# One stage instead of two: the routing of a product-key layer joined to the multiplication by U rows

## The diff under test

`route_phase` is gone as a stage; its code stands, engine by engine, ahead of that of `rows_phase`, with its buffers in the arena, and the barrier between them falls away. GpSimd loads U rows at once. VectorE and ScalarE split rows 0 and 1 behind column 11 of the routing, and row 2 around the last search. TensorE multiplies rows 0 and 1 (`LEAD`) behind its last scores. Each tile still has 6 rows, numbered 2 higher; the last stretch has 2 rows fewer. The first split of each tile, `cut(0)`, stands ahead of the candidate sums and the first maxima, not behind them. The functions of the routing are the same but for names (`query_high` and `query_low` are the old `cut_high` and `cut_low`).

```diff
+LEAD = 2
+U_FIRST_AT = 5
-ROW_GATE = TT * ROWS_TILE
+ROW_GATE = LEAD + TT * ROWS_TILE
...
             @block.gpsimd
-                for j in range(2):
-                    load(j, j)
+                for r in range(2 + LEAD):
+                    load(r, r % 2)
...
             @block.scalar
-                        r = t * R + j
-                        A.cut_high(act, r + 1, 1 - j % 2, (t * (R // 2) + (j + 1) // 2) * 16 + 16)
+                        r = LEAD + t * R + j
+                        A.cut_high(act, r + 1, 1 - j % 2, (r + 1) // 2 * 16 + 16)
...
-                A.cut_high(act, 0, 0, 16)
+                for turn in range(HC // 2 - 1):
+                    for p in range(2):
+                        c = turn * 2 + p
+                        query_high(c + 2, p, turn * 16 + 16)
+                        copy_q(c + 1, 1 - p)
+                        copy_s(c, p)
+                    if turn == U_FIRST_AT:
+                        A.cut_high(act, 0, 0, 16)
+                        A.cut_high(act, 1, 1, 16)
+                copy_q(HC - 1, 1)
+                copy_s(HC - 2, 0)
+                copy_s(HC - 1, 1)
+                for r in range(LEAD):
+                    if r + 1 >= 2:
+                        A.cut_high(act, r + 1, (r + 1) % 2, (r + 1) // 2 * 16 + 16)
+                    for h in range(2):
+                        A.gelu(act, r, h)
                 tiles(act, tile)
...
             @block.vector
                 def tile(t, at, sparse, first):
                     def cut(j):
-                        A.cut_low(link, t * R + (j + 1), 1 - j % 2)
+                        A.cut_low(link, LEAD + t * R + (j + 1), 1 - j % 2)
...
+                    cut(0)
                     link(dve.tensor_tensor(cand[:, :, :].rearrange("p h (a b) -> p h a b", b=TOPK),
...
                     link.together([dve.max(best[:, h, 0:8], cand[:, h]) for h in heads])
-                    cut(0)
                     settle(dve, settled)
...
-                A.cut_low(link, 0, 0)
+                for turn in range(HC // 2 - 1):
+                    for p in range(2):
+                        query_low(turn * 2 + (p + 2), p)
+                        search(turn * 2 + p, p)
+                    if turn == U_FIRST_AT:
+                        A.cut_low(link, 0, 0)
+                        A.cut_low(link, 1, 1)
+                search(HC - 2, 0)
+                A.cut_low(link, 2, 0)
+                search(HC - 1, 1)
                 for t in range(FEW):
                     tile(t, DT + t, True, False)
...
             @block.tensor
+                query(HC - 1, 1)
+                scores(HC - 2, 0, HC // 2 * 16)
+                scores(HC - 1, 1, HC // 2 * 16)
+                for r in range(LEAD):
+                    for h in range(2):
+                        A.multiply(pe, r, r % 2, h, range(KD))
                 tiles(pe, tile)
```

More of the change, by code:

```diff
@@ L1484 @@
 NBEST = TOPK * TOPK
[L1486 to L1620, removed]
-                    pe.wait_ge(k_in[p], at)
-                    for h in range(2):
-                        pe.wait_ge(q_cp.sem, q_cp.done(c * 2 + h))
-                        pe.wait_ge(s_cp.sem, s_cp.free(c * 2 + h))
-                        for t in range(4):
-                            last = pe.matmul(psc[h][:, t], qT[:, p, (4 * h + t) * P:(4 * h + t + 1) * P], kT[:, p], start=True, stop=True)
-                        last.then_inc(s_mm.sem, 1)
-                query(0, 0)
-                for turn in range(HC // 2 - 1):
-                    for p in range(2):
-                        c = turn * 2 + p
-                        query(c + 1, 1 - p)
-                        scores(c, p, turn * 16 + 16)
-                query(HC - 1, 1)
-                scores(HC - 2, 0, HC // 2 * 16)
-                scores(HC - 1, 1, HC // 2 * 16)
@@ L1694, in __init__ @@
         self.K, self.h2hi, self.h2lo, self.u, self.ahead = keep, h2hi, h2lo, expert_u, ahead
-        self.ur, self.ge = sb("aur", [P, 2, KD, P]), sb("age", [P, 2, HW])
+        self.tag, self.ur = tag, sb("aur", [P, 2, KD, P])
         self.uhi, self.ulo = sb("auhi", [P, 2, KD, P], F32R), sb("aulo", [P, 2, KD, P], F32R)
@@ L1701, in __init__, with products @@
         self.ge_out = [Steps(sem(f"age_out{tag}{h}"), 1, 16) for h in range(2)]
+    def products(self, nc, ctx):
+        self.ge = ctx.enter_context(nc.sbuf_tensor("age" + self.tag, [P, 2, HW], F32))
     def open(self, eng):
@@ L1751, with rows_phase @@
 ITEMS_REST = ITEMS - ITEMS_BEST - ITEMS_GATE
-ROW_GATE = TT * ROWS_TILE
+LEAD = 2
+U_FIRST_AT = 5
+ROW_GATE = LEAD + TT * ROWS_TILE
 ROW_REST = ROW_GATE + TD // 64 * ROWS_BLOCK
 PER_BEST = 1 + 5 * HEADS + 2 + 3 + 6 + 3 + 4 + ROWS_TILE
-def rows_phase(nc, TV, TI, arena, iT, jT, wT, gates, h2hi, h2lo, expert_u, ahead, few, table, keep):
+def rows_phase(nc, arena, iT, jT, wT, gates, h2hi, h2lo, expert_u, ahead, few, table,
+               w_query, sub_keys, nx, scale2, norm_w, shift2, keep):
     K = keep
@@ L1782, in rows_phase @@
         A = Ahead(nc, ctx, sem, K, h2hi, h2lo, expert_u, ahead, "b", NKEYS)
+        with nc.sbuf_tensor("qwhi", [P, 2, KD, P], F32R) as qwhi, nc.sbuf_tensor("qwlo", [P, 2, KD, P], F32R) as qwlo:
+            pass
+        A.products(nc, ctx)
         stage = arena[:, :].rearrange("p (h i t) -> p h i t", h=2, t=BT)
+        room = Arena(arena)
+        TV, TI = room.take(TT, HC, TOPK), room.take(TT, HC, TOPK)
+        qw = room.take(2, KD, P)
+        here = [nx[:, p].rearrange("p (k n) -> p k n", k=KD) for p in range(2)]
+        ffn_w, scale_row, shift_row = room.take(D), room.take(D), room.take(D)
+        sco = room.take(2, TT, NKEYS)
+        s2 = room.take(TT, NKEYS)
+        qT, kT = room.take(2, T), room.take(2, P)
+        tv, tix = room.take(TT, TOPK), room.take(TT, TOPK, kind=U32)
         room = Arena(arena)
@@ L1798, in rows_phase @@
         pg = [ctx.enter_context(nc.psum_tensor(f"gp{i}", [P, G, P], F32)) for i in range(2)]
+        psc = pg
+        pq = [ctx.enter_context(nc.psum_tensor(f"rpq{i}", [P, HALF], F32)) for i in range(2)]
+        rows_in = [sem(f"rows_in{i}") for i in range(3)]
+        w_in, k_in = [sem(f"rw_in{i}") for i in range(2)], [sem(f"rk_in{i}") for i in range(2)]
+        qhi_done, qlo_done = Steps(sem("rhi_done"), 2), Steps(sem("rlo_done"), 2)
+        q_mm, q_cp = Steps(sem("rq_mm"), 4), Steps(sem("rq_cp"), 2)
+        s_mm, s_cp = Steps(sem("rs_mm"), 4), Steps(sem("rs_cp"), 2)
+        top_done = Steps(sem("rtop_done"), 2)
+        r_settled = sem("r_settled")
         pick_done, pick_mm, bm_done, be_done = (sem(n) for n in ("pick_done", "pick_mm", "bm_done", "be_done"))
@@ L1834, in load @@
                     A.load(pool, r, p, r)
-                for j in range(2):
-                    load(j, j)
+                for r in range(2 + LEAD):
+                    load(r, r % 2)
                 for f in range(FEW):
                     for j in range(R):
-                        load(f * R + (j + 2), j % 2)
+                        load(LEAD + f * R + (j + 2), j % 2)
                 pool.wait_ge(index_done, FEW)
@@ L1847, in _ @@
                             few.gather(pool, table, d, h, i)
-                            load(d * R + (FEW * R + i + 2), i % 2)
+                            load(LEAD + d * R + (FEW * R + i + 2), i % 2)
                         for j in range(RING, R):
-                            load(d * R + (FEW * R + j + 2), j % 2)
+                            load(LEAD + d * R + (FEW * R + j + 2), j % 2)
                 def block_rows(turn):
@@ L1876, in _ @@
             def _(sp):
+                for steps in (qhi_done, qlo_done, q_mm, q_cp, s_mm, s_cp, top_done):
+                    steps.open(sp)
+                for p in range(2):
+                    sp.dma_start(kT[:, p], sub_keys[p]).then_inc(k_in[p], 16)
+                for dst, src, landed in zip((scale_row, ffn_w, shift_row), (scale2, norm_w, shift2), rows_in):
+                    sp.dma_start(dst, src.to_broadcast([P, D])).then_inc(landed, 16)
+                for turn in range(1, HC // 2):
+                    for p in range(2):
+                        c = turn * 2 + p
+                        sp.wait_ge(qlo_done.sem, qlo_done.free(c))
+                        sp.dma_start(qw[:, p], w_query[bass.ds(c, 1)].rearrange("o p k n -> (o p) k n")).then_inc(w_in[p], 16)
+                        sp.wait_ge(s_mm.sem, s_mm.free(c * 2 + 1))
+                        sp.dma_start(kT[:, p], sub_keys[bass.ds(c, 1)].rearrange("o d k -> (o d) k")).then_inc(k_in[p], 16)
                 with sp.Fori(0, ROW_GATE) as r:
@@ L1947, in rest_rows, with query_high, cut_first, copy_q @@
                         act.activation(few.dot[:, :, :], few.dot[:, :, :], ACT.Gelu).then_inc(act_done, 1)
-                A.cut_high(act, 0, 0, 16)
+                def query_high(c, p, at):
+                    act.wait_ge(w_in[p], at)
+                    act.wait_ge(q_mm.sem, q_mm.free(c * 2 + 1))
```

(88 more changed lines are left out.)

## What the kernel has to compute

```
def block(xb):                                   # 128 tokens at a time, 1024 in all
    qy = (xb @ w_query).reshape(128, 8, 2, 128)  # 16 queries for a token
    s = einsum('phcd,hckd->phck', qy, sub_keys)  # 128 scores for each query
    top_s, top_i = top_k(s, 16)
    cand_s = top_s[:, :, 0, :, None] + top_s[:, :, 1, None, :]      # 16 x 16 sums a head
    best_s, best_j = top_k(cand_s.reshape(128, 8, 256), 16)
    experts = (the pair of key numbers that best_j names)
    gate = softmax(best_s)
    act = gelu(einsum('pd,phkd->phk', xb, expert_u[experts]))
    return einsum('phk,phkd->pd', gate * act, expert_v[experts])
```

## Baseline

| what | value |
|---|---|
| time, median of 3 runs (lowest to highest) | 3586.72 us (3586.11 to 3587.93) |
| span of the profiled execution | 3586.0 us |
| TensorE (PE) busy | 3358.9 us, 94% of the span |
| VectorE (DVE) busy | 2581.0 us, 72% |
| ScalarE (ACT) busy | 1175.5 us, 33% |
| from 990 to 1200 us (most of the routing, first U row): PE busy, DVE busy | 179.2 us, 179.1 us |
| from 1360 to 1460 us (dense tiles): PE busy, DVE busy, ACT busy | 100.0 us, 91.5 us, 29.0 us |
| from 1760 to 1860 us (blocks): PE busy, DVE busy | 95.5 us, 88.5 us |
| granted TensorE clock from 990 to 1200 us, and from 1360 to 1460 us | 0.93, 1.00 |

### Its profile

How to read it: one execution, slowest core, us unless ns; L and a number is a source line. 1 busy time by engine, 2 the same in 40 slices (tenths; PEclk the granted TensorE clock), 3 DMA queues, 4 the chain that set the end, 5 groups by cost and what they waited for, 6 DMA issues and landing times. The chain is left out here.

```text
span 3586.0 us, 53735 instructions
## 1 busy us (share of the span) xinstructions
PE 3358.9 (94%) x18867; PEld 3063.5 (85%) x18867; DVE 2581.0 (72%) x4943; ACT 1175.5 (33%) x2011; POOL 849.9 (24%) x904
## 2 busy tenths in 40 slices
PE   5997999899799799999999999998899999999998
PEld 4997999878688799999999999998688888888886
DVE  6435777454688889988988666761777777777777
ACT  3003556442322222237777322222222222222220
POOL 1000111111000011111111566651233333333331
PEclk8998999999899899999999999999999999999999
DMA  6622222154111244546676899984989898989896
GB/s 255 221 99 93 79 90 90 50 185 130 61 47 35 90 145 142 160 145 237 233 268 245 305 342 344 347 314 136 280 284 292 283 294 282 294 281 295 280 294 242
DMA packets 420834, 743.17 MB, mean 207 GB/s; under 512 B 224368, under 2 KB 275744, under 8 KB 416032
## 3 DMA queue, kind: packets, MB, share of 16 engines
q0 software_dynamic: 98624, 369.14, 29.9%
q1 hardware_dynamic: 318624, 318.99, 28.2%
q10 hardware_dynamic: 3392, 52.47, 3.5%
HBM read 607.30 MB, written 133.19 MB: 206 GB/s over the span
## 5 line engine op out<-in xcount | busy, mean ns | idle before, releaser
L466 PE MATMUL apab<-h2hi,auhib 128*128 128x384 f32 x2048 | 706.5, 345 | 43.4 <-DVEq L60 39.0
L467 PE MATMUL apab<-h2lo,auhib 128*128 128x384 f32 x2048 | 688.2, 336 | 0.0
L468 PE MATMUL apab<-h2hi,aulob 128*128 128x384 f32 x2048 | 688.0, 336 | 0.0
L1661 POOL DMA_INDIRECT vrow<-in_expert_v,fw_now x256 | 312.4, 1220 | 716.7 <-DVE acc L1687 699.1
L466 PEld LDWEIGHTS apab<-h2hi,auhib 128*128 128x128 f32 x2048 | 387.7, 189 | 49.1 <-DVEq L60 43.7
L467 PEld LDWEIGHTS apab<-h2lo,auhib 128*128 128x128 f32 x2048 | 387.7, 189 | 0.0
L468 PEld LDWEIGHTS apab<-h2hi,aulob 128*128 128x128 f32 x2048 | 386.9, 189 | 0.0
L1745 ACT ACTIVATE ageb<-apab 128x384 f32<-128x384 f32 x256 | 125.8, 492 | 659.6 <-PE apab L468 640.8
L1687 DVE SCALAR_TENSOR_TENSOR acc<-vrow,fw_share,acc 128x1024 f32<-128x1024 f32 x256 | 327.1, 1278 | 0.9 <-DVE ga L2236 0.5
L2306 PE MATMUL evo<-vhi,Hhi 128*128 128x512 f32 x768 | 300.4, 391 | 12.8 <-DVE acc L2262 8.8
L1710 POOL DMA_DIRECT2D aurb<-in_expert_u x128 | 71.6, 560 | 997.5 <-DVEq L60 697.4
(11 more groups left out here) (319 smaller groups left out, 7412.7 us busy)
## 6 DMA issues: line engine op xcount, KB each, us to landing
aurb<-in_expert_u POOLq DMA_DIRECT2D x128, 512.0 KB, 4.6
vraw<-in_expert_v SPq DMA_DIRECT2D x128, 512.0 KB, 4.0
ahead_dram<-ageb SPq DMA_DIRECT2D x256, 192.0 KB, 4.7
gates_dram<-arena ACTq DMA_DIRECT2D x12, 4096.0 KB, 12.0
ga<-ahead_dram SPq DMA_DIRECT2D x128, 384.0 KB, 5.9
gr<-gates_dram SPq DMA_DIRECT2D x128, 384.0 KB, 7.6
late<-in_w_ada SPq DMA_DIRECT2D x48, 512.0 KB, 5.9
gw<-in_w_in POOLq DMA_DIRECT2D x8, 1408.0 KB, 8.5
```

What stands on the lines that cost most here:

```text
L466: pe.matmul(out, lhi, rhi, start=(k == 0), stop=False)
L467: pe.matmul(out, lhi, rlo, start=False, stop=False)
L468: return pe.matmul(out, llo, rhi, start=False, stop=(k == n - 1))
L1661: pool.indirect_dma_start(self.ring[i], None, table, bass.IndirectOffsetOnAxis(ap=self.now[:, h, i:i + 1], axis=0)).then_inc(self.row_in[i ...
```

## Expected

The prediction took TensorE to bound the kernel around the change, 100% busy in the dense tiles but idle for 28.9 us before the first U row. 24 us won and 26 us lost cancel: 3588 us, range 3573 to 3600.

## Measured

About level: a run takes 0.24% more time than it did.

The changed kernel takes 3594.84 us (median of 6 runs, 3593.8 to 3600.99) against 3586.41 us for the kernel before (median of 6, 3581.73 to 3587.93). The ratio is 1.0024, with a 95% interval of 1.0013 to 1.0035: slower by about 8 us, or 0.24%. The profiled execution has a span of 3593.3 us against 3586.0 us.

The account below looks back on a forecast made before the run.

Parts of the forecast that it names:

- the last stretch: Rows at the end of the kernel: those done early were counted in full as won, five instead of two, 26 us.
- the likeliest case: Whole kernel: gain and loss cancel, 3588 us, within 0.2% of the kernel before; chance 0.55.
- the case that came true, slower: Whole kernel: slower than the kernel before by more than 0.2%; chance 0.20.
- the front: From the last scores to about 1209 us: five rows done instead of two, 26 us, less about 2 us; won 24 us.
- the dense tiles: Six tiles with dot products: period about 54.8 us against 50.3, about 4.4 us lost each, 26 us in all.
- In-order waiting: VectorE in a dense tile: waits 7 us at cut 0, not 1.9; cut 0 to cut 4 takes 43.6 us, not 38.8.
- The hold-up in the routing: Routing: the two splits behind column 11 hold the queries up by about 2 us.
- the wait for the split of row 4: Ahead of the tiles: row 4 waits some 4 us for the candidates and the first top 8, ending near 1209 us.
- The sparse tiles: Tiles without dot products: they lose next to nothing.
- The strongest way to slower: Six dense tiles: each stall drops TensorE's clock, costing 3 us each, which gives 3606 us; no chance of its own given.

## Afterwards

### Why the prediction was right, and what it mis-sized

**The main cause.** The kernel got slower by 8 us because cut 0, the first split of a U row in each tile, was moved ahead of VectorE's candidate sums and first maxima. VectorE works its list in order, so it waits there for a row to be multiplied while 5 us of work that needs nothing of the wait stand behind it. With that call put back and all else left as changed, the kernel took 3565.1 us, 22 us less than the kernel before and 30 us less than the changed one; with that call alone moved in the kernel before, it took 3616.5 us, 29 us more. The two halves of the change, -22 and +29 us, add up to +7 us, against +8 us measured for the whole.

**The total: within the range, but not the likeliest case, and partly luck.** The measured 3594.84 us lies in the range of 3573 to 3600 us. It is 0.24% above the kernel before, though, just outside the 0.2% that had the chance of 0.55; the case that came true, slower, had 0.20. The forecast of 3588 us was the sum of 24 us won and 26 us lost. In the two profiled executions, 7.3 us apart, the parts are: 3.0 us from the earlier start of the routing, 20.9 us won in the front, 28.8 us lost in the dense tiles, 1.6 us gained between the tiles and the blocks, and 3.9 us missing from what two rows fewer should save in the last stretch. Three parts were off to the same side, by 3.1, 2.8 and 3.9 us; the 3.0 and 1.6 us, of which the prediction has nothing, took about half of that back.

**In-order waiting: right.** The prediction read from the trace of before that VectorE would stand 7 us at cut 0 instead of 1.9, and that the 5 us of work which it used to do ahead of cut 0 would then make it late at cut 4. The trace after shows 7.04 us, and 43.6 us from cut 0 to cut 4, as forecast. The Trainium skill, on the page "PSUM — Partial Sum Buffer", section "Engine vs sequencer instructions", calls the queues of ScalarE, VectorE and GpSimd strict FIFO; the 7.04 us of idle time ahead of work that was free to run agrees.

**The front: right in kind, 24 us forecast, 20.9 measured.** The prediction said that five rows instead of two would be done near 1209 us, a win of 26 us, less 2 us by which the two extra splits hold up the routing. Five rows were done at 1211.1 us against two at 1210.6: 3 x 8.32 - 0.5 = 24.4 us, which looks like the forecast. But the routing had started 3.0 us earlier in that execution (first copy of query products at 957.42 us, before at 960.46). The five profiled kernels lie between 957.4 and 960.5 us there, the two with two stages at 959.0 and 960.5, so it isn't shown that the change has a part in this. Counted from that copy to the end of the second tile, the kernel before took 333.3 us for 12 rows and the changed one 329.1 us for 14: 4.2 + 2 x 8.32 = 20.9 us. Two terms were too small. The hold-up in the routing is 3.8 us, not 2: from the first copy to the last score copy 205.3 us pass instead of 201.5 (205.3 us in both other kernels with the joined stage, 201.6 us in the two-stage kernel with cut 0 moved). And the wait for the split of row 4, forecast at some 4 us and measured at 3.58, had TensorE run at half the clock behind it (0.50 from 1200 to 1205 us): 18 matmuls started 0.32 us apart instead of 0.17, some 2.7 us that the sum did not have.

**The dense tiles: right in kind, 26 us forecast, 28.8 measured.** The period was put at 54.8 us against 50.3, 4.4 us more for each of six tiles. Measured were 54.0 us for the first and 55.1 to 55.5 us for the others, 4.8 us more on average. From the end of cut 4 to the next cut 0 pass 10.3 us, not 9.9 (1386.82 to 1397.11 us), and in four of the six tiles the row behind a stall runs partly at half the clock. The sparse tiles were forecast to lose next to nothing; the second took 50.4 us instead of 49.9.

**The last stretch: this step failed.** The prediction took for granted that two rows done early are two rows less at the end, 16.6 us. In the profiles the last stretch got shorter by 12.7 us only. There VectorE also waits for gathered rows, and the first 46 rows of that stretch, in which rows are gathered, took 408.7 us against 405.1 before. The joined kernel with cut 0 put back took 410.5 us for them, the one with cut 0 between the sums and the maxima 410.4, and the two-stage kernel with cut 0 moved 407.2 us: the three joined kernels are the three slowest. That is one execution of each, and runs of the kernel before on one chip lay 14 us apart; where these 4 us come from stays open.

**The strongest way to slower: no.** It had the six stalls drop TensorE's clock at 3 us each and the time at 3606 us. The clock did drop, in four of six, for some 1.2 us each, but that row's delay was mostly taken out of the next wait (0.90 us behind the stalls without the drop, none behind those with it): behind the first dense tile, those with the drop took 55.4 to 55.5 us, those without it 55.1 us.

### What to carry to other kernels

A wait in an engine's list holds up everything behind it, so a step that waits on a ring belongs behind the work that needs nothing of it, up to the point where its consumer would run dry (no run here went that far). Moving a step earlier in the list makes it no earlier if its input isn't there; it makes all the rest later. A change with two effects of opposite sign looks like no change: its parts are worth a run each, and here one call put back turned +8 us into -22 us.

### What the runs showed of the hardware

TensorE's clock fell after waits far shorter than the long gap of before, and not each time. In the kernel after, TensorE's timeline around a stall of 2.37 us:

```profile
1319.38 0.34 PE L468 MATMUL apab<-h2hi,aulob 128*128 128x384 f32 x1
1322.09 0.69 PE L466 MATMUL apab<-h2hi,auhib 128*128 128x384 f32 x1 [2.37 <-DVEq L60]
1322.57 0.52 PE L467 MATMUL apab<-h2lo,auhib 128*128 128x384 f32 x1
1322.89 0.52 PE L468 MATMUL apab<-h2hi,aulob 128*128 128x384 f32 x1
...
1325.13 0.41 PE L466 MATMUL apab<-h2hi,auhib 128*128 128x384 f32 x1
1325.38 0.34 PE L467 MATMUL apab<-h2lo,auhib 128*128 128x384 f32 x1
1325.56 0.34 PE L468 MATMUL apab<-h2hi,aulob 128*128 128x384 f32 x1
```

From the second matmul to the tenth (1322.57 to 1325.13 us) starts lie 0.32 us apart, and soon after 0.17 us: the two levels of 1.2 and 2.4 GHz. Eight steps of 0.15 us more make 1.2 us. Three stretches of 10 us in the kernel after, each around such a stall (busy times of the five engines, then clock, DMA share, GB/s):

```profile
1318.00:1328.00 10.00, 7.63 (x36) 7.31 (x36) 9.72 (x8) 3.03 (x4) 0.53 (x1) 0.83 0.23 72
1373.00:1383.00 10.00, 7.63 (x44) 7.31 (x44) 9.75 (x7) 4.09 (x5) 0.53 (x1) 1.00 0.23 75
...
1483.00:1493.00 10.00, 7.61 (x35) 7.29 (x34) 9.75 (x7) 3.04 (x4) 0.53 (x1) 0.83 0.25 79
```

TensorE is busy for the same 7.6 us in all three, behind the same wait of 2.4 us, but the granted clock is 0.83 in two and 1.00 in one; over the six dense tiles it was 0.83 four times and 1.00 twice. The Trainium skill, "TensorE: Matmul & The Clock Gate", Part 1, says that the idle array is throttled to half rate and that the number of slow matmuls varies from run to run of one kernel; here it varies between like stalls of one execution. In the kernel with cut 0 between sums and maxima the clock stayed at 1.00 behind a stall of 2.16 us (1199 to 1205 us), and from 1340 to 1590 us, where no stall is longer than 1.13 us. Behind the 3.58 us in front of row 4 of the changed kernel it was 0.50.
